# Forgetting attention with the column term added on VectorE, and four column blocks of the local half placed first

### What is the reference?

```python
# forgetting attention, 8 heads of 128
cum = jnp.cumsum(log_sigmoid(fgate_logit + b_f), axis=1)
s = einsum('bqhd,bkhd->bhqk', qi, k) * scale
s = s + cum_q[..., None] - cum_k          # the column term is -cum_k
s = jnp.where(kpos <= qpos, s, NEG_INF)
p = softmax(s);  o_fox = einsum('bhqk,bkhd->bqhd', p, v)
...
y_fox = (o_fox * jax.nn.silu(g_fox)) @ w_br_fox
y_swa = (o_swa * jax.nn.silu(g_swa)) @ w_br_swa     # the local half
merged = sigmoid(m_fox) * y_fox + sigmoid(m_swa) * y_swa
sub = merged @ w_out
x = layer_norm(ALPHA * x + gate * sub) * ln_g + ln_b
```

### What was edited?

The column term leaves TensorE: the cumulated gates are stored to DRAM, one head's row is loaded to all partitions (`c_cols`), and one fused VectorE operation adds it to the negated scores, writes the sum to `fp_w` and reduces its minimum; the exponentials read `fp_w`. In the gating, VectorE multiplies the output by the gate and then by the sigmoid; GpSimd has no part in it. Four column blocks of the local half's branch product, in place of two, come before the forgetting half's four; the two extra ones use the banks of `zP`. Some VectorE and ScalarE steps of the last head are put in another order.

```diff
-        def og_gate(pool, n):
-            pool.wait_ge(og_sig, n + 1)
-            nc.gpsimd.tensor_tensor(go_in[:, OG_PLACE[n], 0, :], go_in[:, OG_PLACE[n], 0, :], og_sg[:, n % 2, :],
-                                    ALU.mult).then_inc(og_g, 1)
+        def og_first(dve, n):
+            og_loaded(dve, n)
+            nc.vector.tensor_tensor(go_in[:, place, 1, :], go_in[:, place, 1, :], go_in[:, place, 0, :], ALU.mult
+                                    ).then_inc(og_g, 1)
+        def og_product(dve, n):
+            dve.wait_ge(og_g, n + 1)
+            dve.wait_ge(og_sig, n + 1)
+            nc.vector.tensor_tensor(go_in[:, place, 1, :], go_in[:, place, 1, :], og_sg[:, n % 2, :], ALU.mult
                                     ).then_inc(og_t, 1)
...
                     sp.dma_start(fv_raw[:], proj_d[ds(h + B_FV, 1), :, :] ...
+                    if not (isinstance(h, int) and h == 0):
+                        sp.wait_ge(max_ready, 32 + 8 * h)
+                    sp.dma_start(c_cols[:], cum_d[ds(h, 1), :].broadcast_to([P, SEQ])).then_inc(c_cols_loaded, 16)
...
                         nc.scalar.activation(fp_w[:, 0:i + 1, :].rearrange("p j t -> p (j t)"),
-                                             sP[:, :, :].rearrange("p a t -> p (a t)")[:, 0:(i + 1) * P], ACT.Exp,
-                                             bias=neg_max[:, 0:1], accum_out=row_sum[:, 0:1]).then_inc(f_exp, 1)
+                                             fp_w[:, 0:i + 1, :].rearrange("p j t -> p (j t)"), ACT.Exp,
+                                             bias=neg_max[:, 0:1], scale=-1.0, accum_out=row_sum[:, 0:1]
+                                             ).then_inc(f_exp, 1)
...
-                        nc.vector.tensor_reduce(neg_max[:, 0:1],
-                                                sP[:, :, :].rearrange("p a t -> p (a t)")[:, 0:(i + 1) * P],
-                                                AX.X, ALU.max, negate=True).then_inc(max_ready, 1)
+                        if i == 0:
+                            dve.wait_ge(c_cols_loaded, 16 * h + 16)
+                        nc.vector.memset(row_sum[:, 1:2], 0.0)
+                        nc.vector.tensor_tensor_reduce(fp_w[:, 0:i + 1, :].rearrange("p j t -> p (j t)"),
+                                                       c_cols[:, 0:(i + 1) * P],
+                                                       sP[:, :, :].rearrange("p a t -> p (a t)")[:, 0:(i + 1) * P],
+                                                       1.0, FAR, ALU.add, ALU.min, neg_max[:, 0:1]
+                                                       ).then_inc(max_ready, 1)
...
                     after(q + 2, 2, 6, not last)
-                    if last:
-                        split_lo(dve, TAIL + 1, 1)
-                    half_out(7)
                     if last:
                         og_product(dve, 4)
                         og_product(dve, 5)
                         og_low(dve, 4)
                         og_low(dve, 5)
+                        split_lo(dve, TAIL + 1, 1)
+                        og_first(dve, 6)
+                        og_first(dve, 7)
                         og_product(dve, 6)
                         og_product(dve, 7)
+                    half_out(7)
+                    if last:
+                        og_low(dve, 6)
+                        og_low(dve, 7)
...
-                        pe.wait_ge(f_exp, 8 * h + i + 1)
+                        pe.wait_ge(max_ready, 32 + 8 * h + i)
...
-                            nc.tensor.matmul(dst, fcq[:], cum_k[:, c0:c1], start=True, stop=False)
-                            if a == i // 4:
-                                nc.tensor.matmul(sP[:, a, (i % 4) * P:(i % 4 + 1) * P], ident_r[:], mask_r[:],
-                                                 start=False, stop=False)
                             for part, (fq, fk) in enumerate(((fq_hi, fk_hi), (fq_hi, fk_lo), (fq_lo, fk_hi))):
-                                last = nc.tensor.matmul(dst, fq[:], fk[:, c0:c1], start=False, stop=(part == 2))
+                                last = nc.tensor.matmul(dst, fq[:], fk[:, c0:c1], start=(part == 0), stop=(part == 2))
+                                if part == 0 and a == i // 4:
+                                    nc.tensor.matmul(sP[:, a, (i % 4) * P:(i % 4 + 1) * P], ident_r[:], mask_r[:],
+                                                     start=False, stop=False)
...
                 load_og(sp, 6)
-                load_chunk(sp, TAIL + 2, 0, wbf_v[:, :, 0:P])
+                load_chunk(sp, TAIL + 2, 0, wbs_v[:, :, 2 * P:3 * P])
                 aux_in(0, 0)
-                load_chunk(sp, TAIL + 3, 1, wbf_v[:, :, P:2 * P])
+                load_chunk(sp, TAIL + 3, 1, wbs_v[:, :, 3 * P:4 * P])
+                for nb in range(2):
+                    load_chunk(sp, TAIL + 4 + nb, nb, wbf_v[:, :, nb * P:(nb + 1) * P])
...
+                    for nb in range(2, 4):
+                        pe.wait_ge(chunk_lo, TAIL + 1 + 4 * turn_of + nb)
+                        if br == 1 and nb == 3:
+                            pe.wait_ge(f_o, 4 * FOX_HEADS + 1)
+                        for k in range(8):
+                            last = y_product(br, y_bank(br, nb), nb % 2, k)
+                        last.then_inc(chunk_used, 1)
```

More of the change, by code:

```diff
@@ L130, in build @@
     gate_d = nc.dram_tensor("gate_scratch", (1, D), F32).ap()
+    cum_d = nc.dram_tensor("cum_scratch", (FOX_HEADS, SEQ), F32).ap()
     q_heads = proj_d[B_SQ:B_SK].rearrange("b (e d) t -> d (b e) t", d=SWA_D)
@@ L198, in og_sigmoid @@
             if n >= 2:
-                act.wait_ge(og_g, n - 1)
+                act.wait_ge(og_t, n - 1)
             nc.scalar.activation(og_sg[:, n % 2, :], go_in[:, OG_PLACE[n], 0, :], ACT.Sigmoid).then_inc(og_sig, 1)
-        def og_gate(pool, n):
-            pool.wait_ge(og_sig, n + 1)
-            nc.gpsimd.tensor_tensor(go_in[:, OG_PLACE[n], 0, :], go_in[:, OG_PLACE[n], 0, :], og_sg[:, n % 2, :],
-                                    ALU.mult).then_inc(og_g, 1)
-        def og_product(dve, n):
+        def og_first(dve, n):
             og_loaded(dve, n)
-            dve.wait_ge(og_g, n + 1)
             place = OG_PLACE[n]
             nc.vector.tensor_tensor(go_in[:, place, 1, :], go_in[:, place, 1, :], go_in[:, place, 0, :], ALU.mult
+                                    ).then_inc(og_g, 1)
+        def og_product(dve, n):
+            dve.wait_ge(og_g, n + 1)
+            dve.wait_ge(og_sig, n + 1)
+            place = OG_PLACE[n]
+            nc.vector.tensor_tensor(go_in[:, place, 1, :], go_in[:, place, 1, :], og_sg[:, n % 2, :], ALU.mult
                                     ).then_inc(og_t, 1)
@@ L265, in build @@
             mask_r = sb("mask_r", [P, P], F32R, main)
-            cum_k = sb("cum_k", [P, SEQ], F32R, main)
-            head_sel = sb("head_sel", [P, FOX_HEADS], F32, main)
+            c_cols = sb("c_cols", [P, SEQ], F32, main)
             c_sb = sb("c_sb", [P, KD + 1], F32, main)
@@ L329, in build @@
                 fv_lo = sb("fv_lo", [P, 8, P], F32R, s3)
-                fcq = sb("fcq", [P, P], F32R, s3)
                 fpT = sb("fpT", [P, 8, 2, 2, P], F32R, s3)
@@ L392, in build @@
             cum_done = sem("cum_done")
-            cum_hi = sem("cum_hi")
-            cum_ready = sem("cum_ready")
+            cum_stored = sem("cum_stored")
+            c_cols_loaded = sem("c_cols_loaded")
             s_loaded = [sem("s_loaded_0"), sem("s_loaded_1")]
@@ L608, in attend_in @@
                                  .rearrange("a p t -> p (a t)")).then_inc(s_loaded[par], 16)
-                sp.wait_ge(cum_ready, 1)
+                sp.wait_ge(cum_stored, 16)
                 for n in TILES:
@@ L717, in main_sync @@
                 load_chunk(sp, TAIL, 0, wbs_v[:, :, 0:P])
+                load_chunk(sp, TAIL + 1, 1, wbs_v[:, :, P:2 * P], first=True)
                 sp.wait_ge(product_done, ended + 3)
@@ L721, in main_sync @@
                 load_og(sp, 3)
-                load_chunk(sp, TAIL + 1, 1, wbs_v[:, :, P:2 * P], first=True)
                 sp.wait_ge(product_done, ended + 5)
@@ L742, in main_gpsimd @@
                                         pattern=[[-1, P]], channel_multiplier=1).then_inc(ident_ready, 1)
[L743 to L746, removed]
                 own(nc.gpsimd.memset(mask_f[:], 0.0))
                 own(nc.gpsimd.affine_select(out=mask_f[:], in_=mask_f[:], compare_op=ALU.is_ge,
-                                            fill=NEG, base=0, pattern=[[-1, P]], channel_multiplier=1))
+                                            fill=-NEG, base=0, pattern=[[-1, P]], channel_multiplier=1))
                 own(nc.gpsimd.tensor_copy(mask_r[:], mask_f[:]))
                 pool.wait_ge(ident_ready, 1)
-                own(nc.gpsimd.tensor_copy(ident_r[:], ident[:]))
-                nc.gpsimd.memset(cum_k[:].bitcast(F32), 0.0).then_inc(consts, 1)
```

(128 more changed lines are left out.)

3 lines of the change are left out of this document (removed).

### What does the profiler show before the change?

One profiled execution on the slowest core, in us unless ns is written; L12 is line 12 of the kernel. 1 busy time (PEld: TensorE's weight loads), 2 busy tenths in 40 slices (PEclk: granted clock), 3 DMA queues, 4 the chain that ended last, 5 costly groups with the idle time before them and its releaser, 6 DMA issues.

```text
span 2819.4 us, 39259 instructions
## 1 busy us (share of the span) xinstructions
PE 2677.7 (95%) x12257; PEld 2187.0 (78%) x12257; DVE 1826.3 (65%) x2830; ACT 1141.0 (40%) x2089; POOL 276.7 (10%) x300
## 2 busy tenths in 40 slices
PE   5899999999999999999989999999979999999995
PEld 3578887787877888888778888888858888888884
DVE  6856667786658778777776666666674455644345
ACT  5423335333325555555554444444443332334211
POOL 0000000111210000000001111111130010024003
PEclk9999999999999999999999999999989999999997
DMA  7656773577663334333545444544465455556442
GB/s 274 193 180 231 202 209 108 137 172 169 155 140 98 115 111 116 112 115 116 181 125 116 112 98 112 114 93 107 97 195 161 141 183 179 160 164 191 159 135 103
DMA packets 327708, 414.24 MB, mean 147 GB/s; under 512 B 20240, under 2 KB 231248, under 8 KB 323920
## 3 DMA queue, kind: packets, MB, share of 16 engines
q1 hardware_dynamic: 284992, 338.84, 38.3%
q0 software_dynamic: 29584, 66.09, 12.6%
q10 hardware_dynamic: 13056, 8.39, 1.1%
HBM read 293.71 MB, written 119.55 MB: 147 GB/s over the span
## 4 chain that ended last, share of the span: by engine, by line
PE 86%; DVE 6%; ACT 3%; issue 2%; DMA 2%; POOL 1%; SPq 0%; ACTq 0%; DVEq 0%; POOLq 0%
PE pA L1767 18%; PE pD L1767 17%; PE pC L1767 17%; PE zP L2413 12%; PE yP L2366 12%; PE tP L1673 2%; PE sP L1909 2%; PE oP L1929 1%; DVE w_sum L1229 1%; PE sP L1735 1%; ACT sp_w L1001 1%; PE sP L1904 1%; PE oP L1931 1%; DMA ada_ring<-in_w_ada_dram 1%; PE sP L1847 1%
## 5 line engine op out<-in xcount | busy, mean ns | idle before, releaser
L1234 DVE TENSOR_TENSOR w_lo<-w_sum,w_hi 128x512 fp32r<-128x512 f32 x336 | 231.2, 691 | 189.9 <-ACT w_hi L844 189.1
L1767 PE MATMUL pC<-b_hi,w_hi 128*128 128x512 f32 x784 | 312.4, 398 | 22.3 <-ACT ctile L858 18.5
L1767 PE MATMUL pA<-b_hi,w_hi 128*128 128x512 f32 x784 | 309.2, 394 | 6.3 <-DVE w_lo L1234 2.8
L1767 PE MATMUL pD<-b_hi,w_hi 128*128 128x512 f32 x784 | 307.7, 392 | 3.7 <-ACT ctile L858 3.7
L1767 PE MATMUL pC<-b_hi,w_lo 128*128 128x512 f32 x784 | 310.6, 396 | 0.0
L1767 PE MATMUL pC<-b_lo,w_hi 128*128 128x512 f32 x784 | 308.9, 394 | 0.0
L1767 PE MATMUL pA<-b_lo,w_hi 128*128 128x512 f32 x784 | 307.8, 393 | 0.0
L1767 PE MATMUL pA<-b_hi,w_lo 128*128 128x512 f32 x784 | 307.7, 392 | 0.0
L1767 PE MATMUL pD<-b_hi,w_lo 128*128 128x512 f32 x784 | 306.1, 390 | 0.0
L1767 PE MATMUL pD<-b_lo,w_hi 128*128 128x512 f32 x784 | 306.0, 390 | 0.0
L170 ACT CAST w_hi<-w_raw 128x1024 fp32r<-128x1024 f32 x128 | 134.9, 1054 | 412.0 <-PE zP L2413 211.1
(11 more groups left out here) (266 smaller groups left out, 5070.7 us busy)
## 6 DMA issues: line engine op xcount, KB each, us to landing
w_raw<-in_w_in_dram SPq DMA_DIRECT2D x168, 512.0 KB, 5.7
proj_scratch<-ctile SPq DMA_DIRECT2D x168, 256.0 KB, 2.2
proj_scratch<-ctile POOLq DMA_DIRECT2D x168, 256.0 KB, 6.1
bg_raw<-in_w_ada_dram SPq DMA_DIRECT2D x64, 512.0 KB, 4.0
w_raw<-in_w_out_dram SPq DMA_DIRECT2D x64, 512.0 KB, 3.8
w_raw<-in_w_br_swa_dram SPq DMA_DIRECT2D x32, 512.0 KB, 4.1
w_raw<-in_w_br_fox_dram SPq DMA_DIRECT2D x32, 512.0 KB, 3.9
aux<-proj_scratch SPq DMA_DIRECT2D x64, 256.0 KB, 3.9
```

Of the source, the lines that this page charges most:

```text
L1234: nc.vector.tensor_tensor(ring(k, True), factor(k), ring(k, False).bitcast(F32), ALU.subtract).then_inc(in_lo, 1)
L1767: last = nc.tensor.matmul(bank(r, k)[:], w[:, j, :], b[:, j, :], start=(k < 4 and n == 0), stop=(n == 11), skip_group_check=True)
```

### How long did it take before?

| what | value |
|---|---|
| median of 3 runs | 2821.46 us (2820.21 to 2824.82) |
| the profiled execution | 2821.04 us, span 2819.4 us |
| mean granted TensorE clock | 0.982 |
| PE busy | 2677.7 us (95%) |
| DVE busy | 1826.3 us (65%) |
| ACT busy | 1141.0 us (40%) |
| POOL busy | 276.7 us (10%) |
| chain that ended last | PE 86%, DVE 6%, ACT 3%, issue 2%, DMA 2%, POOL 1% |

### Faster or slower?

The edit hardly moved the run time (-0.2%).

The changed kernel took 2816.15 us (median of 20 runs) against 2822.72 us for the kernel before in the same comparison: ratio 0.998, interval [0.9974, 0.9986]. It is faster, by about 6.6 us, where some 22 were forecast.

The account below looks back on a forecast made before the run. TensorE was taken to set the pace, full in the heads and held up at the transition: 2821.5 - 17 (heads) + 1 (unhidden VectorE time) - 5 (transition) = about 2800 us, range 2790 to 2810.

Parts of the forecast that it names:

- VectorE's added work stays hidden: Forgetting heads: VectorE's extra work, some 2 us per head, should stay hidden; 1 us in all was allowed for unhidden time.
- The heads give 17 us: Forgetting heads: dropping 96 column-term matmuls takes 17 us off a TensorE busy 77.31 of 78.00 us.
- Two more local blocks fill the hole at the transition: Transition: 48 more matmuls of 0.23 us, 11 us of work, could fill TensorE's idle time; 5 us counted as won.
- the hole: Transition, 2066 to 2098 us: TensorE worked only 16 of 32 us, held by low parts of gated outputs for 16.1 us.
- The later blocks queue for weights: Transition: a caveat that later column blocks wait for their weights; no size of its own was given.
- The 0.90 of the DMA engines: Transition: transfers were said to take 0.90 of the DMA engines between 2066 and 2098 us.
- The other worry: Transition: head 8's last output stands behind more VectorE work and holds back the last load; no size of its own.
- VectorE no longer alternates with GpSimd: Transition, gating: VectorE's multiplications no longer take turns with GpSimd's; no size apart from the 5 us for the transition.
- The prediction's way to the slower side: Heads: longer row operation holds TensorE 0.4 us in 64 query blocks (26 us), transition wins nothing: 2830 us; slower 0.03.

### Why was the prediction wrong?

The main cause of the outcome: taking the column term from TensorE won 12 us and gating by VectorE about 6, and the order of four local blocks (column blocks 0 to 3 of the local half ahead of the forgetting half's) lost 11 to 13 of these, because in its load queue the weights of the next column block stand behind the merge gate of the one before. With the column term alone the kernel took 2809.2 us; with VectorE gating and the old two-block order 2803.2; with the four blocks as changed 2816.2; and with the four blocks and only the load queue reordered 2804.9. The median before was 2821.3 to 2822.7 us in these comparisons. The forecast was 2800 us, 16 less than measured: about 11 of these lie in the transition (5 us won were forecast, 5.9 lost in the traces) and 5 in the heads.

- *VectorE's added work stays hidden* (1 us was allowed for what does not). Right. The fused operation over 1024 columns took 1.22 us against 1.23 for the plain reduction. With the column-term matmuls dropped and nothing put in their place the kernel took 2809.25 us, the same as with the fused operation.
- *The heads give 17 us, since their TensorE is full.* Mis-sized: 11.9 us in the traces, 12.1 with the column term moved alone. The score groups did shrink by 2.16 us per head, 17 in all. But a head got only 1.6 us shorter, since about 0.56 us per head appeared as longer gaps between the starts of other matmuls. That is not VectorE's new work, as it came also with the column term left out altogether. Its largest part, 0.37 us, is a wait for ScalarE's copy out of an accumulator bank: that copy ends a chain from the turned weights over ScalarE, VectorE, the row operation and the exponentials, which starts before the scores and does not shorten with them. A TensorE at 77.31 of 78.00 us has its neighbours only just keeping up. That the chain's start is the reason is read from the timeline; no run shortened it.
- *Two more local blocks fill the hole at the transition, and it wins 5 us.* This is the step that failed. The part behind the last scores got 5.9 us longer (775.4 to 781.3). "The later blocks queue for weights" was said and given no price; the 5 us were counted as won without it. Its price: TensorE stood 4.97 us ahead of block 3 of the forgetting half and 4.39 ahead of block 4, and matmuls behind these waits started 0.43 us apart in place of 0.23. The two full-width sets of 24 matmuls after them took 8.1 and 6.9 us where 5.4 is usual. Together that is 13.5 of the 14.0 us by which the part behind the heads shortened with the reordered queue. VectorE ordered a weight split between the two halves of the merge, the merge released the gate, and the gate released the next load: a loop of 11.4 us per block, where a block is 5.4 us of work. Transfers were not at their limit there: in the 8 us ahead of one gate nothing was moved at all. The 0.90 of the DMA engines that the prediction gave for the hole held for its first 16 us; in its second 16 us the share was 0.60. The other worry, that head 8's last output holds back the last load, cost nothing: that load was asked for 31.3 us after the last scores began, 31.4 in the kernel before.
- *The extra blocks as such.* They filled no hole: the four-block order with a mended queue (2804.9) was no faster than the two-block order (2803.2). TensorE stood 8.0 us directly ahead of the first extra block, because its weights were asked for behind the queue's waits for head 8's last output and the last projections, and behind the last loads of gated outputs; in the two-block order it stood 7.2 us in the same place, for the forgetting half's first weights. With these weights asked for ahead of those waits too, the waits in front of both extra blocks fell from 7.2 to 2.9 us, and 3.5 us appeared ahead of the forgetting half; the time was 2800.5 us, which is not clear of the noise of either.
- *VectorE no longer alternates with GpSimd.* Right, and the part of the transition that paid: TensorE's wait for gated outputs fell from 15.5 to 3.2 us and that for weights rose from 1.6 to 8.6, 5.3 us less in all, and the kernel by about 6 (2809.2 to 2803.2, with intervals that overlap). The reordered steps and the one earlier load that came with it have a share in this that no run separates.

The prediction's way to the slower side, the row operation holding TensorE 0.4 us in each of 64 blocks, did not occur: over one head TensorE was busy 76.79 of 77.90 us.

### What carries over to other kernels?

Before new work is put into a gap, follow the queue that feeds it: write down, for each load, the wait in front of it, and what that wait itself needs. If a load waits for a gate, the gate for a merge, and the merge for the split of the load before, the turn of that loop has to be shorter than the work of one block (here 11.4 us against 5.4). And when work is taken off an engine that is 99% busy, allow for the chains of its neighbours keeping part of it: here 5 of 17 us.

### What did the runs show of the hardware?

- A fused add, write and minimum of 128x1024 values in float32, one operand from the accumulator banks, takes VectorE 1.22 us plus 0.08 for reading out the result, as long as a plain reduction (1.23).
- A VectorE product of 128x512 with both inputs in SBUF took 0.68 us alone and up to 1.77 beside GpSimd's products, which took 1.26 to 1.95. The Trainium skill, "SBUF — State Buffer", section "Who interferes with whom", says that a VectorE instruction with two SBUF inputs contends with a GpSimd instruction that reads SBUF; the trace agrees: 1.77 us is near 1.94, the sum of one product of each (0.68 and at least 1.26).
- TensorE had been busy at a granted clock of 1.00. After its wait of 4.97 us the clock was 0.58 from 2114 to 2122 us, and after that of 4.39 us 0.82 from 2128 to 2136 us (0.5 and 1 are the levels of 1.2 and 2.4 GHz), with 512-column matmuls starting 0.43 us apart at first and 0.23 later. The Trainium skill, "TensorE: Matmul & The Clock Gate", section "What's actually happening", names the same two levels.
